# Feed-forward products of a two-layer float32 block with the weights stationary and the two halves of the input side by side as the moving operand

**Trace summary.** One profiled execution on the slowest core, in us unless ns is written; L12 is line 12 of the kernel. 1 busy time (PEld: TensorE's weight loads), 2 busy tenths in 40 slices (PEclk: granted clock), 3 DMA queues, 4 the chain that ended last, 5 costly groups with the idle time before them and its releaser, 6 DMA issues.

```text
span 2433.9 us, 29834 instructions
## 1 busy us (share of the span) xinstructions
PE 2423.8 (100%) x11152; PEld 2014.7 (83%) x11152; DVE 1322.2 (54%) x1484; ACT 1180.6 (49%) x1489; POOL 59.8 (2%) x100
## 2 busy tenths in 40 slices
PE   9999999999999999999999999999999999999998
PEld 7788888888888888888888888888888888888887
DVE  5775456666666655445454454665545445454544
ACT  6545445555555544445455544544444444444443
POOL 0000000000000000001120000000000000000000
PEclk9999999999999999999999999999999999999999
DMA  7665456666666655556655556556666666666554
GB/s 250 181 176 168 149 183 183 189 185 185 186 185 182 188 190 190 190 190 183 189 165 173 160 161 184 188 185 187 190 190 190 186 190 185 189 192 207 194 193 155
DMA packets 241048, 449.38 MB, mean 185 GB/s; under 512 B 20100, under 2 KB 26980, under 8 KB 240832
## 3 DMA queue, kind: packets, MB, share of 16 engines
q1 hardware_dynamic: 239952, 445.57, 60.9%
q0 software_dynamic: 624, 2.24, 0.3%
q10 hardware_dynamic: 384, 0.37, 0.0%
HBM read 446.02 MB, written 2.10 MB: 184 GB/s over the span
## 4 chain that ended last, share of the span: by engine, by line
PE 99%; issue 0%; DMA 0%; DVE 0%; SPq 0%; ACT 0%; POOLq 0%; POOL 0%; DVEq 0%; ACTq 0%
PE acc L571 31%; PE acc L573 31%; PE acc L572 31%; PE bank L562 3%; PE bank L744 1%; PE bank L772 0%; PE bank L802 0%; PE bank L721 0%; PE bank L773 0%; PE bank L747 0%; DMA x_res<-in_x 0%; PE bank L787 0%; PE acc L611 0%; PE acc L613 0%; PE acc L612 0%
## 5 line engine op out<-in xcount | busy, mean ns | idle before, releaser
L1310 DVE TENSOR_TENSOR w_lo<-w_raw,w_hi 128x1024 fp32r<-128x1024 f32 (+1 forms) x843 | 1029.9, 1222 | 1077.0 <-ACT w_hi L981 1076.0
L981 ACT ACTIVATE w_hi<-w_raw 128x1024 fp32r<-128x1024 f32 (+1 forms) x843 | 890.2, 1056 | 1216.7 <-PE acc L573 1210.8
L571 PE MATMUL acc<-w_hi,xT_hi 128*128 128x512 f32 x2236 | 878.9, 393 | 0.0
L573 PE MATMUL acc<-w_hi,xT_lo 128*128 128x512 f32 x2236 | 868.9, 389 | 0.0
L572 PE MATMUL acc<-w_lo,xT_hi 128*128 128x512 f32 x2236 | 867.7, 388 | 0.0
L573 PEld LDWEIGHTS acc<-w_hi,xT_lo 128*128 128x128 f32 x2236 | 419.7, 188 | 87.6
L571 PEld LDWEIGHTS acc<-w_hi,xT_hi 128*128 128x128 f32 x2236 | 419.9, 188 | 85.1 <-issue 1.6
L572 PEld LDWEIGHTS acc<-w_lo,xT_hi 128*128 128x128 f32 x2236 | 420.2, 188 | 83.2
L571 PE MATMUL acc<-w_hi,f_hi 128*128 128x512 f32 x688 | 268.1, 390 | 0.0
L573 PE MATMUL acc<-w_hi,f_lo 128*128 128x512 f32 x688 | 267.7, 389 | 0.0
L572 PE MATMUL acc<-w_lo,f_hi 128*128 128x512 f32 x688 | 267.6, 389 | 0.0
(11 more groups left out here) (219 smaller groups left out, 1209.3 us busy)
## 6 DMA issues: line engine op xcount, KB each, us to landing
w_raw<-in_w_up SPq DMA_DIRECT2D x264, 512.0 KB, 3.6
w_raw<-in_w_in SPq DMA_DIRECT2D x199, 512.0 KB, 3.6
w_raw<-in_w_down SPq DMA_DIRECT2D x176, 512.0 KB, 3.8
w_raw<-in_w_gate SPq DMA_DIRECT2D x88, 512.0 KB, 3.6
w_raw<-in_w_out SPq DMA_DIRECT2D x64, 512.0 KB, 3.7
w_raw<-in_w_branch_a SPq DMA_DIRECT2D x16, 512.0 KB, 3.8
w_raw<-in_w_branch_b SPq DMA_DIRECT2D x16, 512.0 KB, 3.8
w_raw<-in_w_in SPq DMA_DIRECT2D x10, 320.0 KB, 3.1
```

What stands on the lines that cost most here:

```text
L571: pe.matmul(o, l, w_hi[:, slot, k, 0:width], start=start, stop=False)
L573: last = pe.matmul(o, m, w_hi[:, slot, k, 0:width], start=False, stop=stop)
L981: act.activation(in_slot(w_hi, slot, width), in_slot(w_raw, slot, width), ACT.Copy).then_inc(w_split_hi, 1)
L1310: dve.tensor_tensor(in_slot(w_lo, slot, width), in_slot(w_raw, slot, width), in_slot(w_hi, slot, width).bitcast(F32), ALU.subtract).then_i ...
```

**Timings so far.**

- time, median of 3: 2435.95 us (2435.61 to 2437.43)
- the profiled execution's own time: 2435.73 us
- its span: 2433.9 us
- PE busy: 2423.8 us (100%), 11152 instructions
- PE weight loads busy: 2014.7 us (83%)
- DVE busy / ACT busy: 1322.2 us (54%) / 1180.6 us (49%)
- mean granted TensorE clock: 0.999
- HBM read: 446.02 MB, 184 GB/s over the span
- mean length of a record: 512-column matmul / load of 128x128: 389 to 393 ns / 188 ns
- the same: 256-column matmul by 128x80 weights / their load: 278 ns / 147 to 148 ns

**Reference program.**

```python
def conv_ffn(h, w_up, conv_w, conv_b, w_down):          # first block; w_up is 2048 x 11264
    B, S, _ = h.shape
    up = h @ w_up
    up_p = jnp.pad(up, ((0, 0), (CONV_WIDTH - 1, 0), (0, 0)))
    c = conv_b + sum(conv_w[j] * up_p[:, j:j + S] for j in range(CONV_WIDTH))
    gate, val = jnp.split(c, 2, axis=-1)
    return (jax.nn.silu(gate) * val) @ w_down

x = x + conv_ffn(rmsnorm(x, ffn_norm_g), w_up, conv_w, conv_b, w_down)

# second block; w_gate and w_up are 2048 x 5632 each
hn = rmsnorm_2(h, ffn_norm[l])
h = h + (jax.nn.silu(hn @ w_gate[l]) * (hn @ w_up[l])) @ w_down[l]
```

**Patch.** In both feed-forward phases the roles of the operands are exchanged. The input's two parts lie side by side in one tile, xT, so one matmul with a 128x128 part of w_hi stationary and 512 moving columns gives hi by hi in the lower and hi by lo in the upper half of a bank; a second one, with the same part of w_lo stationary and the 256 columns of the input's high part moving, adds to the lower half. For each slab there are four such pairs, one for each 128 hidden columns, so a chunk has 8 matmuls of 512 columns and 8 of 256, in place of 12 of 512. All 512-column ones of a chunk stand together, and so do the 256-column ones, their order turned from chunk to chunk. A group takes four banks, and all eight are used in turn. The result has hidden columns on the partitions, so the transposes of gate, value and product go. In their place ScalarE copies the upper halves to SBUF, VectorE adds the lower halves and multiplies by rstd, which is spread once per phase over all partitions in rstd_row by two small matmuls; seeds and taps of the convolution, gate and product then read SBUF instead of PSUM. The other phases keep their form.

```diff
     up1 = b
+    put(b + 5, "spread"); put(b + 6, "copy_spread")
...
-        xT_hi, xT_lo = sb("xT_hi", [P, KT, S], F32R), sb("xT_lo", [P, KT, S], F32R)
+        xT = sb("xT", [P, KT, 2, S], F32R)
+        xT_hi, xT_lo = xT[:, :, 0], xT[:, :, 1]
...
+            rstd_row = sb("rstd_row", [P, S], F32, r)
...
+        up_banks = {g0: [[*acc[par], *((T[2], T[3]) if par == g0 % 2 else (T[0], T[1]))] for par in range(2)] for g0 in (G_UP1, G_UP2)}
...
+            def on_spread():
+                spreads[0] += 1
+                wait_bank(0)
+                pe.wait_ge(rstd_ready, 2 * spreads[0])
+                for t in range(NT):
+                    last = pe.matmul(T[0][:, t * P:(t + 1) * P], rstd[:, t:t + 1].to_broadcast([P, P]), ident[:],
+                                     start=True, stop=True)
+                last.then_inc(spread_full, 1)
+                free[0] = (spread_done, spreads[0])
+
...
-            def turned(par, banks, done):
-
-                for b in banks:
-                    four(b, lambda cc, t: stage[:, par, t, (2 * (b % 2) + cc) * P:(2 * (b % 2) + cc + 1) * P], done, 1)
-
-            def taken_before(par):
-
-                pe.wait_ge(acc_taken[par], 2 * group.turns(2, -1) + 2)
-
-            def turn_conv(par, banks, first=False):
-                taken_before(par)
-                if first:
-                    wait_bank(*banks)
-                else:
-
-                    pe.wait_ge(conv_done, convs.value())
-                turned(par, banks, conv_full)
-                convs.now += 2
-
-            def turn_product(par):
-
-                taken_before(par)
-                pe.wait_ge(split_lo, splits.value())
-                turned(0, (0, 1), split_full)
-                splits.now += 2
-
-            def feed_forward(layer, need):
+            def up_turned(g0, par, need, table):
+
+                pe.wait_ge(acc_taken[par], 2 * group.turns(2))
+                for c in range(KT // KC):
+                    if need and c in need:
+                        pe.wait_ge(*need[c])
+                    pe.wait_ge(w_split_lo, chunk.value(1))
+                    slot = chunk.now % RING
+                    for whole in ((True, False) if c % 2 == 0 else (False, True)):
+                        for k in range(KC):
+                            kt = c * KC + k
+                            for q in range(4):
+                                o, part = up_banks[g0][par][q], slice(q * P, (q + 1) * P)
+                                if whole:
+                                    last = pe.matmul(o[:], w_hi[:, slot, k, part], xT[:, kt].rearrange("p h s -> p (h s)"),
+                                                     start=kt == 0, stop=kt == KT - 1)
+                                else:
+                                    last = pe.matmul(o[:, 0:S], w_lo[:, slot, k, part], xT[:, kt, 0], start=False, stop=False)
+                    last.then_inc(w_used, 1)
+                    chunk.now += 1
+                    if table:
+                        run(chunk.now - 1)
+                group.now += 1
+
+            def feed_forward(g0, need):
                 par = group.now % 2
-                whole = list(range(KT // KC))
 
                 def pair(j):
                     first = isinstance(j, int)
-                    if layer == 1:
-                        gate_steps = {} if first else {1: lambda: turn_conv(1 - par, (2, 3))}
-                        value_steps = {1: lambda: turn_conv(par, (0, 1), first)}
-                    else:
-                        gate_steps, value_steps = {} if first else {1: lambda: turn_product(1 - par)}, {}
-                    stream(None, CW, whole, "x", need if first else None, gate_steps, first)
-                    stream(None, CW, whole, "x", None, value_steps, first)
-                if layer == 1:
-
-                    wait_bank(2, 3)
-                counts = {"chunk": chunk, "group": group, "splits": splits, "convs": convs}
-                per = {"chunk": 16, "group": 2, "splits": 0 if layer == 1 else 2,
-                       "convs": 4 if layer == 1 else 0}
-                with_loop(pe, counts, pair, per)
-
-                return {1: lambda: turn_conv(1 - par, (2, 3)) if layer == 1 else turn_product(1 - par)}
+                    up_turned(g0, par, need if first else None, first)
+                    if first:
+                        wait_bank(0, 1)
+                    up_turned(g0, 1 - par, None, first)
+
+                wait_bank(2, 3)
+                with_loop(pe, {"chunk": chunk, "group": group}, pair, {"chunk": 16, "group": 2})
+                for p in range(2):
+                    b = 2 if p == par else 0
+                    free[b] = free[b + 1] = (acc_taken[p], 2 * ((group.now + 1 - p) // 2))
 
...
                 elif name == "w_down_2" and col == 0:
-                    need = {c: (split_lo, now - 2 * (PAIRS - 1) + c + 1) for c in range(FT // KC)}
+                    need = {c: (f_ready, PAIRS + c // 2 + 1) for c in range(0, FT // KC, 2)}
                 elif name == "w_uq_2" and col == 0:
                     need = {0: (split_lo, lats[0])}
                 elif name == "w_ukv_2" and col == 0:
...
+                n_spread[0] += 1
+                act.wait_ge(spread_full, n_spread[0])
+                act.activation(rstd_row[:], T[0][:, 0:S], ACT.Copy).then_inc(spread_done, 1)
+
...
-            def evac_hidden(par):
+            def move_lows(g0, par):
 
                 act.wait_ge(w_used, chunk.value(-LEAD - 1))
-                act.wait_ge(rstd_ready, n_rstd[0])
-                for t in range(NT):
-                    act.activation(stage[:, par, t], acc[par][t][:], ACT.Copy, scale=rstd[:, t:t + 1]).then_inc(acc_taken[par], 1)
-
-            def seed(bank, dest, j, base):
-
+                for q in range(4):
+                    act.activation(stage[:, par].rearrange("p t c -> p (t c)")[:, q * S:(q + 1) * S],
+                                   up_banks[g0][par][q][:, S:2 * S], ACT.Copy).then_inc(lows_out, 1)
+
+            def seed(par, dest, j, base):
+
+                joins.now += 1
+                act.wait_ge(taps_ready, 1)
+                act.wait_ge(joined, joins.value())
+                for q in range(4):
+                    k = CONV_COL + base + q
+                    last = act.activation(dest[:, q], stage[:, par].rearrange("p t c -> p (t c)")[:, q * S:(q + 1) * S],
+                                          ACT.Identity, scale=cols[:, bass.ds(j * 4 + (k + 2 * CT), 1)],
+                                          bias=cols[:, bass.ds(j * 4 + (k + 3 * CT), 1)])
+                    last.then_inc(conv_seeded, 1)
+
+            def silu():
                 convs.now += 1
-                act.wait_ge(taps_ready, 1)
-                act.wait_ge(conv_full, convs.value())
-                for cc in range(2):
-                    k = CONV_COL + base + 2 * (bank % 2) + cc
-                    last = act.activation(dest[:, 2 * (bank % 2) + cc], T[bank][:, cc * S:(cc + 1) * S], ACT.Identity,
-                                          scale=cols[:, bass.ds(j * 4 + (k + 2 * CT), 1)],
-                                          bias=cols[:, bass.ds(j * 4 + (k + 3 * CT), 1)])
-                last.then_inc(conv_seeded, 1)
-
-            def silu():
                 act.wait_ge(conv_done, convs.value())
                 act.activation(half_a, half_a, ACT.Silu).then_inc(silu_done, 1)
+                convs.now += 1
 
             def hidden_high(j):
                 hiddens.now += 1
@@ -1214,45 +1229,38 @@
                 act.activation(f_hi[:, bass.ds(j * 4, 4)], half_b, ACT.Copy).then_inc(hidden_hi, 1)
 
             def gate_silu(par):
-                act.wait_ge(w_used, chunk.value(-LEAD - 1))
-                act.wait_ge(rstd_ready, n_rstd[0])
-                for t in range(NT):
-                    act.activation(half_a.rearrange("p (t a) b -> p t (a b)", t=NT)[:, t], acc[par][t][:], ACT.Silu,
-                                   scale=rstd[:, t:t + 1]).then_inc(acc_taken[par], 1)
-
-            def product_high(j):
-                for b in range(2):
-                    splits.now += 1
-                    act.wait_ge(split_full, splits.value())
-                    act.activation(f_hi[:, bass.ds(j * 4 + 2 * b, 2)].rearrange("p a b -> p (a b)"), T[b][:], ACT.Copy).then_inc(split_hi, 1)
+                joins.now += 1
+                act.wait_ge(joined, joins.value())
+                act.activation(half_a, stage[:, par].rearrange("p t (q s) -> p (t q) s", s=S), ACT.Silu).then_inc(silu_done, 1)
+
+            def pass_joined():
+                joins.now += 1
 
             def feed_forward(layer, g0):
                 par = g0 % 2
 
                 def value_steps(j):
                     if layer == 1:
-                        return {0: lambda: evac_hidden(1 - par), 2: lambda: seed(2, half_b, j, FT),
-                                3: lambda: seed(3, half_b, j, FT), 5: lambda: hidden_high(j)}
```

(142 more changed lines are left out.)

**Outcome.** The edit hardly moved the run time (-0.29%).

| | before | after |
|---|---|---|
| time, median | 2436.56 us (9 runs, taken beside those of after) | 2429.29 us (2429.04 to 2430.21, 9 runs) |
| span of the profiled execution | 2433.9 us | 2427.5 us |
| PE busy, instructions | 2423.8 us, 11152 | 2417.8 us, 12304 |
| PE weight loads busy | 2014.7 us | 2062.7 us |
| DVE / ACT busy | 1322.2 / 1180.6 us | 1422.4 / 1200.3 us |

The ratio is 0.9971, 95% interval 0.9961 to 0.9981: the kernel is 7.3 us faster, half of the 14 us that were forecast.

What follows compares the result with a forecast made beforehand. TensorE, busy for all of the span, was taken to set the time. Transposes worth 28.7 us go and chunk growth of 7 to 19 us comes, 10 to 21 us less; it took 14 us, 2422 us, range 2410 to 2446 us.

Steps and rivals of the forecast that it cites:

- only TensorE's work counts: Whole kernel: new ScalarE and VectorE work, both about half busy, was expected to stay within the three chunks of lead.
- the transposes are worth 28.7 us: Both feed-forward phases: 33 lots of eight transposes go, 22 in the first block and 11 in the second, 0.87 us each.
- the matmuls that spread rstd: Feed-forward phases: the two added matmuls were put at under half a microsecond.
- the short matmuls run at the pace of their columns: Feed-forward chunks: eight 256-column matmuls at 0.116 to 0.120 us each; chunks grow 0.02 to 0.05 us, 7 to 19 us over 352.
- the long matmuls keep their 0.227 us: Feed-forward chunks: the eight remaining 512-column matmuls were priced at 0.227 us each, as before.
- The strongest rival: Feed-forward chunks: full loads pace short matmuls at 0.146 us, chunk grows 0.26 us, about 2499 us; slower overall given 0.18.

**Why the change gained half of what was forecast.**

**The main cause of the outcome.** TensorE sets the time before and after, so the change is worth what it does to TensorE's own stream. It takes away 264 transposes, 28.7 us at the measured 0.108 to 0.109 us each, and splits four of the twelve 512-column matmuls of a chunk into eight of 256 columns. The moving columns are the same, but each matmul costs some 12 ns beside its columns (the line through 0.2267 us for 512 and 0.1463 us for 320 columns reaches 12 ns at no columns, and 0.1194 us at 256). Four more to a chunk in 352 chunks are 17 us, and the changes between long and short matmuls cost 5 us more: two chunks take 5.567 us where they took 5.441 us. That leaves about 7 us, and 7.3 us were measured. In the first block, with two lots of eight transposes to each pair of groups, a group fell from 22.66 to 22.27 us and the phase by 8.5 us. In the second, with one lot, a pair of groups went from 44.44 to 44.54 us, and that phase gave nothing: it lost 1.5 us.

**That only TensorE's work counts: right.** The trace after has PE waits of 1.5 and 0.7 us at the kernel's start and none later, though VectorE has 100 us more to do.

**That the transposes are worth 28.7 us: right.** With three of every four left out of the kernel before, 198 in all, it fell by 21.5 us (ratio 0.9912, 0.9896 to 0.9929), against 21.6 us by the rows of the trace. Two small terms nearly cancel: a whole lot is worth about 0.90 us and not 0.87, an estimated 1 us more in all, and the matmuls that spread rstd, put at under half a microsecond, take 0.45 us in each of the two phases.

**That the short matmuls run at the pace of their columns: right, at the high end.** The forecast drew 0.116 us from a group with narrow 80-column loads and 0.119 us from a line through 512 and 320 columns with full loads, and set its 14 us between the two, which is 0.1186 us. The trace after has 0.1194 us, where the line with full loads had put it, and no more than the 0.120 us at which the forecast's sum ended. Eight to a chunk, over 352 chunks, the 0.0008 us are 2.3 us. The narrow-load rate should have had no share in that middle, since its loads were not those of the new code.

**That the long matmuls keep their 0.227 us: this step failed.** They take 0.2284 us on the mean, since the first few behind a run of short ones are slower: pairs of 0.47, 0.46 and 0.46 us, then 0.45. Sixteen cost 27 ns more than before, and over 176 pairs of chunks that is 4.8 us. The forecast priced each width by itself and had no term for going from one to the other. It is not the new form of the matmul: with the short ones widened to 512 columns, so that every matmul had the same width, they ran at 0.227 us and the kernel took 2725.96 us, as sixteen matmuls of 0.2267 us a chunk make it. It is the order of widths: with the widths grouped by slab, four long and four short, the same matmuls took 2437.08 us, and with long and short in turn 2443.31 us, against 2429.29 us as the change has it. Grouping by slab alone would have lost the whole gain. The two misses, 2.3 and 4.8 us, account for the difference between 14 and 7 us. Without the second the gain would have stayed within the 10 to 21 us that the forecast's sum gave; with it the gain falls below them.

**The strongest rival, that the pace of the loads governs the short matmuls: not at 256 columns, but near.** It was priced at 0.146 us for each short one and 2499 us, from 320-column matmuls; 0.146 us was the pace of their columns. But there is a floor not far below. With the short matmuls cut to 192 columns they fell to 0.112 us, where the line through the wider ones would give 0.093, with loads starting 0.111 us apart, and the kernel took 2405.36 us in place of the 2354 us that this line would give. The Trainium skill, in "TensorE: Matmul & The Clock Gate", section "LDWEIGHTS (loading the stationary operand)", puts a load at the number of its columns over 1.2, in ns, which is 107 ns for 128 columns; the trace, at 0.111 us from one 128x128 load to the next, agrees within 5 ns. It does not agree for four transposes in the kernel before, whose loads have 88 rows and 128 columns: three of these loads take from 30.13 to 30.36 us, 0.077 us each, where 128 columns would give 107 ns by that section of the Trainium skill. There the measurement decides, so the number of columns alone does not set the distance between loads. The same page of the Trainium skill, section "Back-to-back issue gap", says that the spacing of load and matmul pairs is set by both operations; here 192 columns at 0.112 us and 512 at 0.227 us fit that, the first with the distance of the loads and the second with the columns. That full loads, and nothing else in the pair, make the floor was not tested with narrower loads.

**What stays open.** What exactly slows the first long matmuls behind short ones is not shown. The traces fit a lead of the loads that the short ones use up: a load for a long matmul behind a short one starts 0.11 us ahead, one within a run of long ones 0.23 us ahead, and behind the 192-column ones, whose pace the loads set, the first long pair is slowest, 0.48 us. But by the starts in the trace the first five long matmuls take 235, 236, 228, 232 and 231 ns in place of 227, and all behind the first have loads that start early again, 0.22 to 0.23 us ahead. And the cost of a change is no constant: six more in two chunks cost 7 ns each, thirty more 2.7 ns each, since in the dense order the short ones become cheaper, 0.117 us, while the long ones rise to 0.236 us, and a run of four long ones or of one ends before its slow stretch does. Neither a version whose widths change less than twice in two chunks was tried, nor the change in the first block alone, where all of its gain arose.

**What to carry to other kernels.**

When TensorE is busy all the time, count matmuls as well as moving columns: here each one costs 12 ns beside its columns, so the four more of a chunk, 0.063 us with the changes of width, use up the 0.90 us of one lot of eight transposes in 14 chunks. The first block has a lot in every 8 chunks and gained 8.5 us; the second has one in 16 and lost 1.5 us, so by these numbers it would be better left as it was (an estimate, not run). Take the price of a matmul from rows with the same width of moving and stationary operand, and add a term for each place where a run of short ones meets long ones. Between 256 and 192 moving columns a floor of about 0.11 us with full loads takes over (the line through the longer ones meets it near 236 columns, an estimate), so little is gained by making such matmuls shorter.

**What the runs showed of the hardware.**

- Matmuls in fp32r with full loads at full granted clock (the 2.4 GHz level): 0.2267 us for 512 columns, 0.146 for 320, 0.119 for 256, and 0.112 for 192, in step with the loads, 0.111 us apart.
- Order alone was worth 14 us of 2429: the same matmuls took 2429.29 us grouped by width over a chunk, 2437.08 us over a slab, and 2443.31 us in turn.
- Rotating over four PSUM banks from matmul to matmul, and having the weights stationary in place of the input, changed nothing: 0.227 us both ways.
